# Strassen's seven products in three more matrix products of a two-block model, with another order of the seven and modulation chunks dealt evenly

### What is the reference?

```python
def first_block(x, c, ...):
    cs = jax.nn.silu(c)
    for l in range(DEPTH):                       # DEPTH = 2
        mod = (cs @ ada_w[l] + ada_b[l])...      # 9 vectors of 1024
        h = _rmsnorm(x, norm_g[l, 0]) * (1.0 + mod[:, 0, 1]) + mod[:, 0, 0]
        x = x + 0.5 * mod[:, 0, 2] * _swiglu(h, ffn_w_gate[l, 0], ffn_w_up[l, 0], ffn_w_down[l, 0])
        h = _rmsnorm(x, norm_g[l, 1]) * (1.0 + mod[:, 1, 1]) + mod[:, 1, 0]
        x = x + mod[:, 1, 2] * _mixer(h, w_in[l], conv_w[l], w_conv_out[l], w_attn_out[l], w_o[l], rel_bias)
        h = _rmsnorm(x, norm_g[l, 2]) * (1.0 + mod[:, 2, 1]) + mod[:, 2, 0]
        x = x + 0.5 * mod[:, 2, 2] * _swiglu(h, ffn_w_gate[l, 1], ffn_w_up[l, 1], ffn_w_down[l, 1])

def _mixer(h, w_in, conv_w, w_conv_out, w_attn_out, w_o, rel_bias):
    u = h @ w_in                                 # 1024 x 9728
    q, k, v, cb, cc, ch, g_conv, g_attn = jnp.split(u, splits, axis=-1)
    y_conv = (cb * _causal_dwconv(cc * ch, conv_w)) @ w_conv_out
    ...                                          # three groups of dilated window attention
    merged = jax.nn.sigmoid(g_conv) * y_conv + jax.nn.sigmoid(g_attn) * y_attn
    return merged @ w_o
```

### What was edited?

`qk` chunks 2 to 5, all of `v` and all of `ccch` become seven-product chunks. In `v` the tokens are the stationary operand, so its seven products keep 256 columns. In every seven-product chunk, the feed-forward nets' too, the two products that need no sum come first, one behind the other, and the sums are made in the order in which the others need them. The wait for the whole `mid` ahead of the down projection becomes a wait for each tile; the first weight sums of a stage are made in the stage before it. Modulation chunks move: `up0` 6 to 4, `down0` 0 to 2, `qk` 6 to 3, `v` 0 to 3, `up2` 4 to 2, `down2` 0 to 2; the scale comes ahead of the shift. Ahead of the first logits TensorE waits until all eight PSUM banks are read.

```diff
-    down_fast = lambda src: Linear(4, 2, 44 * P, src, fast=0, x_tile=DT)
+    down_fast = lambda src: Linear(4, 2, 44 * P, src, 2, 0, "mamamm", 0, 1, x_tile=DT)
...
     layer = {
-        "norm0": norm, "up0": up_rms("up", "mmmamamamamamamm" "m"), "down0": down_fast("down"),
+        "norm0": norm, "up0": up_rms("up", "mmmammammammamm"), "down0": down_fast("down"),
         "norm1": norm,
-        "qk": Linear(6, 4, 32 * P, "w_qk", 6, 1, biased=4), "v": Linear(3, 4, 32 * P, "w_v"),
+        "qk": Linear(6, 4, 32 * P, "w_qk", 3, 1, "mmammamam", 2, biased=4, token_sums=4),
+        "v": Linear(3, 4, 32 * P, "w_v", 3, 0, "amamam", 0),
         "logits0": logits,
-        "ccch": Linear(4, 4, 32 * P, "w_ccch"),
+        "ccch": Linear(4, 4, 32 * P, "w_ccch", fast=0, odd=1, u_set=4),
         "logits1": logits,
         "cb": Linear(2, 4, 32 * P, "w_cb"),
...
-        "norm2": norm, "up2": up_rms("up", "mmmamammammammm"), "down2": down_fast("down"),
+        "norm2": norm, "up2": up_rms("up", "mmmmmammmammm"), "down2": down_fast("down"),
...
+                if lin.source == "w_v":
+                    for i in range(lin.depth):
+                        mm = pe.matmul(half(bank_of), right(i), left(0, i), start=(first and i == 0),
+                                       stop=(i == lin.depth - 1), skip_group_check=not first)
+                    return mm
...
 
                 pe.wait_ge(bank_free[x_b], reads(p, x_b, x_free))
-                if block_set and n == 0:
-                    block_set()
-                product(lin, x_b, tile_of(0, 0), block(0, 0), True).then_inc(bank_full[x_b], 1)
-
-                weights_ready(1)
+                product(lin, x_b, tile_of(0, 0), first_block(0), True).then_inc(bank_full[x_b], 1)
+
+                pe.wait_ge(bank_free[z_b], reads(p, z_b, z_free))
+                product(lin, z_b, tile_of(0, 1), first_block(1), True).then_inc(bank_full[z_b], 1)
+
+                weights_ready(2)
+                copied(1)
+                tokens_ready(2)
+                product(lin, x_b, sum_of(1), tokens(1), False).then_inc(bank_full[x_b], 1)
+
                 pe.wait_ge(bank_free[y_b], reads(p, y_b, y_free))
-                if n == 0:
-                    pe.wait_ge(*sums_set(1))
                 product(lin, y_b, sum_of(0), tokens(0), True).then_inc(bank_full[y_b], 1)
 
                 weights_ready(3)
-                copied(1)
-                if n == 0:
-                    pe.wait_ge(*sums_set(3))
-                product(lin, x_b, sum_of(1), tokens(1), False).then_inc(bank_full[x_b], 1)
-
-                pe.wait_ge(bank_free[z_b], reads(p, z_b, z_free))
-                product(lin, z_b, tile_of(0, 1), block(1, 0), True).then_inc(bank_full[z_b], 1)
-
+                copied(2)
+                tokens_ready(3)
+                product(lin, x_b, tile_of(1, 0), tokens(2), False).then_inc(bank_full[x_b], 1)
+
+                weights_ready(4)
                 copied(3)
-                product(lin, x_b, tile_of(1, 0), tokens(2), False).then_inc(bank_full[x_b], 1)
-
-                weights_ready(4)
                 product(lin, y_b, sum_of(2), block(1, 1), False).then_inc(bank_full[y_b], 1)
 
                 copied(4)
-                if n == 0:
-                    pe.wait_ge(*sums_set(4))
+                tokens_ready(4)
                 product(lin, x_b, tile_of(1, 1), tokens(3), False).then_inc(chunk_done[slot], 1)
 
...
             def ffn(up, down, area, ready=None, after=None, rms_of=None):
+                first = up.what.fast
                 linear(up, lambda k, n: h[:, k, :], ready, rms_of=rms_of,
-                       fast=(area, lambda k, t: lambda i: h[:, 4 * k + i, half_of_tokens[t]],
-                             lambda k: (signal["token_sums"], up.of("token_sums", k))))
-                pe.wait_ge(signal["mid"], up.of("mid", up.what.fasts))
-
+                       fast=(area, h_block, lambda k: (signal["token_sums"], up.of("token_sums", k))))
+                if down.what.fast is None:
+                    pe.wait_ge(signal["mid"], up.of("mid", up.what.fasts))
                 linear(down, lambda k, n: mid[:, k, :], after=after,
                        fast=(downs, lambda k, t: lambda i: mid[:, 2 * i + k, half_of_tokens[t]],
-                             lambda k: (signal["mid_sums"], up.of("mid_sums", up.what.also["mid_sums"]))))
-
+                             lambda k: (signal["mid_sums"], up.of("mid_sums", up.what.also["mid_sums"])),
+                             lambda i: (signal["mid"], up.of("mid", max(i - first, 0) + 1))))
...
                 ffn(on("up0"), on("down0"), ups, on("norm0"), rms_of=on("norm0"))
-                linear(on("qk"), lambda k, n: h[:, k, :], on("norm1"), rms_of=on("norm1"))
-                v_product(on("v"))
+                linear(on("qk"), lambda k, n: h[:, k, :], on("norm1"), rms_of=on("norm1"),
+                       fast=(mixer, h_block, lambda k: (signal["token_sums"], on("qk").of("token_sums", k))))
+                linear(on("v"), None, fast=(mixer, h_block))
+                for b in range(BANKS):
+                    pe.wait_ge(bank_free[b], reads(on("v"), b))
                 logits(on("logits0"), 0)
-                linear(on("ccch"), lambda k, n: h[:, k, :])
+                linear(on("ccch"), None, fast=(mixer, h_block))
                 logits(on("logits1"), 1)
...
                 dve.wait_ge(chunk_in[slot], use * 16 + 16)
                 dve.tensor_tensor(s1, a21, a22, ALU.add).then_inc(signal["weight_sums"], 1)
-                dve.tensor_tensor(a21, a11, a21, ALU.subtract).then_inc(signal["weight_sums"], 1)
                 dve.wait_ge(signal["weight_sums"], p.of("weight_sums", 4 * n + 1))
                 dve.tensor_tensor(s2, s1, a11, ALU.subtract).then_inc(signal["weight_sums"], 1)
-                dve.wait_ge(signal["weight_sums"], p.of("weight_sums", 4 * n + 3))
+                dve.tensor_tensor(a21, a11, a21, ALU.subtract).then_inc(signal["weight_sums"], 1)
+                dve.wait_ge(signal["weight_sums"], p.of("weight_sums", 4 * n + 2))
                 dve.tensor_tensor(s4, a12, s2, ALU.subtract).then_inc(signal["weight_sums"], 1)
...
+            def first_weight_sums(p, area, prev):
+
+                weight_sums(p, 0, main_slot(p, 0), area, main_slot(prev, prev.what.chunks - 2))
+
+            def fast_stage(p, area, chunk_end, sums=None, plain=None, tokens=None, prev=None, then=None):
+
...
+
+                for pos, (kind, j) in enumerate(lin.order):
+                    if kind == "ada":
+                        sums(j, 0, p.slot(pos))
+                    elif j < lin.fast - 1:
+                        plain(j, 0, p.slot(pos))
+                    elif j == lin.fast - 1:
+                        tokens()
+                    else:
+                        if j or not prev:
+                            weight_sums(p, j, p.slot(pos), area, twice_before(j))
+                        if j > lin.fast:
+                            chunk_end(j - 1)
+                        elif j:
+                            plain(j - 1, 0, main_slot(p, j - 1))
+                if then:
+                    then()
+                chunk_end(lin.chunks - 1)
...
+                def v_end(j):
+                    part = lambda t, n: vtok[:, t, j * 512 + n * S:j * 512 + (n + 1) * S].rearrange("p (g s) -> p g s", g=2)
+                    quadrants(on("v"), j, mixer, part(0, 0), part(1, 0), part(1, 1))
+
+                fast_stage(on("v"), mixer, v_end, ada_sums(on("v"), 12), prev=on("qk"),
+                           then=lambda: first_weight_sums(on("ccch"), mixer, on("v")))
+                ada_next(on("v"), (gate_cols, *ada_b(1, 2, 3, l)), (new_shift_scale, *ada_b(2, 0, 2, l)))
...
+
+                def conv_input(j):
+                    (x_b, _, x_free), (y_b, _, y_free), _ = on("ccch").what.at[j]
+                    both = mixer.both((j + 1) % 2)
+                    dve.wait_ge(bank_free[x_b], reads(on("ccch"), x_b, x_free) + 1)
+                    dve.wait_ge(bank_free[y_b], reads(on("ccch"), y_b, y_free) + 1)
+                    dve.tensor_tensor(u_t[:, 2 * j:2 * j + 2, :], both[:, 0], both[:, 1], ALU.mult).then_inc(signal["u_set"], 1)
+
+                def ccch_end(j):
+                    if j:
+                        conv_input(j - 1)
+                    both_quadrants(on("ccch"), j, mixer)
+
+                fast_stage(on("ccch"), mixer, ccch_end, prev=on("v"))
+                conv_input(3)
+                dve.wait_ge(signal["u_set"], on("ccch").of("u_set", 4))
...
+SCALE_FIRST = [2, 3, 0, 1, 4, 5]
+LAYER_ADA = [6 * sub + n for sub in range(2) for n in SCALE_FIRST] + list(range(12, 18))
+MIXER_ADA = SCALE_FIRST + list(range(6, 12))
```

More of the change, by code:

```diff
@@ L62, with __init__ @@
 class Linear:
-    def __init__(self, chunks, groups, width, source, adas=0, head=0, order=None, fast=None, **also):
+    def __init__(self, chunks, groups, width, source, adas=0, head=0, order=None, fast=None, odd=0, **also):
```

(137 more changed lines are left out.)

99 lines of the change are left out of this document (51 added, 48 removed).

### What did one profiled run look like?

One profiled execution on the slowest core, in us unless ns is written; L12 is line 12 of the kernel. 1 busy time (PEld: TensorE's weight loads), 2 busy tenths in 40 slices (PEclk: granted clock), 3 DMA queues, 4 the chain that ended last, 5 costly groups with the idle time before them and its releaser, 6 DMA issues.

```text
span 3181.5 us, 64710 instructions
## 1 busy us (share of the span) xinstructions
PE 3024.8 (95%) x27390; PEld 2635.5 (83%) x27391; DVE 1431.4 (45%) x2829; ACT 562.6 (18%) x1326; POOL 15.6 (0%) x27
## 2 busy tenths in 40 slices
PE   5999999999999999999999999996999999999999
PEld 4998888899999888889998778985787678767875
DVE  6863333277486423336755448898321112111212
ACT  1111004121111100312111302135211101110111
POOL 0000000000000000000000000000000000000000
PEclk8999999999999999999999999998999999999999
DMA  7746645355375564535637346822287898889885
GB/s 304 309 181 224 239 159 192 129 209 229 138 291 204 200 259 159 192 133 212 242 134 277 133 160 265 322 116 81 102 322 284 307 357 330 317 312 359 321 310 205
DMA packets 55527, 732.94 MB, mean 230 GB/s; under 512 B 6609, under 2 KB 6793, under 8 KB 10805
## 3 DMA queue, kind: packets, MB, share of 16 engines
q1 hardware_dynamic: 51364, 716.68, 58.7%
q0 software_dynamic: 3984, 13.74, 1.2%
HBM read 729.31 MB, written 4.23 MB: 231 GB/s over the span
## 4 chain that ended last, share of the span: by engine, by line
PE 79%; DMA 12%; DVE 6%; issue 2%; ACT 1%; SPq 0%; DVEq 0%; ACTq 0%
PE psum L791 25%; PE psum L710 22%; PE psum L1265 11%; PE psum L1308 10%; DMA ring<-in_up_dram 4%; PE psum L778 3%; DMA ring<-in_up_e_dram 3%; PE psum L865 3%; DVE ring L1792 2%; DMA ring<-in_w_qk_dram 1%; DMA ring<-in_down_e_dram 1%; PE psum L1289 1%; PE psum L1324 1%; DVE work L1778 1%; DMA ring<-in_ada_dram 1%
## 5 line engine op out<-in xcount | busy, mean ns | idle before, releaser
L791 PE MATMUL psum<-h_t,ring 128*128 128x256 f32 x2944 | 642.8, 380 | 8.2 <-DMA ring<-in_w_qk_dram 5.2
L791 PEld LDWEIGHTS psum<-h_t,ring 128*128 128x128 f32 x2944 | 558.0, 190 | 90.5 <-issue 11.5
L1265 PE MATMUL psum<-h_t,ring 128*64 128x96 f32 x11264 | 470.3, 246 | 10.0 <-DMA ring<-in_up_e_dram 9.7
L1265 PEld LDWEIGHTS psum<-h_t,ring 128*64 128x64 f32 x11264 | 466.5, 137 | 13.0 <-issue 11.9
L710 PE MATMUL psum<-work,ring 128*128 128x128 f32 x2880 | 344.5, 276 | 8.6 <-DVE work L1922 8.6
L710 PEld LDWEIGHTS psum<-work,ring 128*128 128x128 f32 x2880 | 333.5, 193 | 9.3 <-issue 9.3
L1308 PE MATMUL psum<-ring,work 128*96 128x512 f32 x704 | 304.1, 593 | 1.2 <-DMA ring<-in_down_e_dram 1.0
L1792 DVE SCALAR_TENSOR_TENSOR ring<-ring,cond 128x1024 f32<-128x1024 f32 x240 | 279.3, 1220 | 57.3 <-DMA ring<-in_ada_dram 57.3
L710 PE MATMUL psum<-work 128*128 128x128 f32 x2528 | 296.7, 276 | 4.2 <-DVE work L1876 4.2
L791 PE MATMUL psum<-work,ring 128*128 128x256 f32 x1344 | 294.9, 382 | 4.2 <-DVE work L1922 2.6
L710 PEld LDWEIGHTS psum<-work 128*128 128x128 f32 x2528 | 290.2, 193 | 4.3 <-DVE work L1876 4.3
(11 more groups left out here) (375 smaller groups left out, 2449.6 us busy)
## 6 DMA issues: line engine op xcount, KB each, us to landing
ring<-in_up_e_dram SPq DMA_DIRECT2D x64, 2048.0 KB, 7.8
ring<-in_ada_dram SPq DMA_DIRECT2D x60, 2048.0 KB, 7.9
ring<-in_up_dram SPq DMA_DIRECT2D x55, 2048.0 KB, 12.0
ring<-in_down_e_dram SPq DMA_DIRECT2D x32, 1792.0 KB, 8.6
ring<-in_down_dram SPq DMA_DIRECT2D x20, 2816.0 KB, 10.0
ring<-in_up_e_dram SPq DMA_DIRECT2D x32, 1536.0 KB, 8.5
ring<-in_down_e_dram SPq DMA_DIRECT2D x16, 2048.0 KB, 8.3
ring<-in_w_qk_dram SPq DMA_DIRECT2D x12, 2048.0 KB, 9.7
```

Source lines behind the costliest of these rows:

```text
L791: mm = pe.matmul(half(b), w, moving(k, j * lin.groups + m), start=(k == 0), stop=(k == depth - 1))
L1265: mm = pe.matmul(half(b)[lo:hi, 0:width], w[:, lo:hi], h[:, k, 0:width], start=(k == 0), stop=(k == lin.depth - 1))
```

### What were the times without the change?

| | before |
|---|---|
| time, median of 3 runs | 3187.43 us |
| profiled execution | 3183.68 us |
| its span | 3181.5 us |
| TensorE (PE) busy | 3024.8 us, 95% |
| weight loads (PEld) busy | 2635.5 us, 83% |
| VectorE (DVE) busy | 1431.4 us, 45% |
| ScalarE (ACT) busy | 562.6 us, 18% |
| DMA | 732.94 MB, mean 230 GB/s |
| mean granted TensorE clock | 0.987 |

### What happened to the run time?

The edit saved 0.78% of the run time.

The changed kernel takes 3162.97 us (median of 4 runs, 3157.16 to 3167.39) against 3187.39 for the kernel before on the same chip: a ratio of 0.9922, 95% interval 0.9906 to 0.9937, or 24 us faster. The forecast was 3142 us, 45 us faster: the right side, and the time lies within the range, but the forecast gain is nearly twice the measured one.

A forecast was written before the change was run, and what follows sets the result against it. TensorE was taken to bound the kernel where the change acts. A layer gains 5.4 + 9.7 + 2 + 5 + 3.5 - 3 = 22.6 us, two layers 45: about 3142 us, 3120 to 3170 in 8 of 10 cases.

The forecast's parts named there:

- feed-forward parts: Up0 and up2 together 5 us less a layer, the down projections' wait for the last gating 3.5 less; 17.0 in all.
- the mixers: In each layer qk 9.7, ccch 5.4 and v 2 us less, against 3 us of new tails; 28.2 in all.
- TensorE was the limit, and what leaves it comes off the end: In v, ccch and mostly qk TensorE is busy throughout, so instructions removed shorten the kernel if VectorE and the ring keep up.
- Ccch: Four plain chunks of 13.9 us become seven-product chunks of 12.5 us: 5.4 us less a layer.
- Up0: First feed-forward up stage: falls from 117.9 us to up2's level with four modulation chunks, 114.2.
- up2: Second feed-forward up stage of a layer: gains about 1 us.
- the down projection's early start: Most of the 4.3 us that down projections wait for the last gating in a layer goes: 3.5 us less.
- Qk at 9.7 us less a layer: Five plain chunks, 73.6 us, become one plain and four of 12.5, 63.9 us, unhindered because modulation is halved.
- slow side: Four weight sums, queued on VectorE, stand bare before each of 22 new seven-product chunks: 108 us more, 3250; slower given 0.04.
- V at 2 us less: Seven eighths of 41.7 us would save 5.2, but three modulation chunks alternate with v's weights, so only 2 us a layer.
- The tails, 3 us a layer: Logits waiting for v's last adds and copies, and VectorE finishing ccch's last results: about 1.5 us more each.

### Why was the prediction right on the side and forecast nearly twice the gain?

The main cause of the measured outcome: in the first block TensorE was the limit and got less to do and less to wait for, which made that block 32.0 us shorter by the chain of work that ended last; the second block, for which nothing was counted, became 12.0 us longer. Two new waits kept the gain at 24 us. The larger is for a shared PSUM bank: a seven-product chunk writes three of the eight banks, chunk by chunk from the trios (0, 1, 2), (3, 4, 5) and (6, 7, 2), of which the third and the first share bank 2. With the trios cut to the two that share none, and nothing else changed but that, the kernel took 3141.23 us, ratio 0.9835, and all 20.1 us of waits for that bank were gone. The other is v's modulation: with the banks apart and that modulation moved to ccch, the kernel took 3122.2 us against 3190.63 before (ratio 0.9780); as changed it has 0.9922.

The table gives the same by the chains, one profiled execution of each kernel, in us, both layers added up. The last four columns name what was altered in the changed kernel. The forecast counted a gain of 17.0 for the feed-forward parts and 28.2 for the mixers. The profiled execution before lies 3.8 us below that kernel's median, so the gains here add up to less than 24 us.

| | before | changed | banks apart | v's modulation in ccch | both | qk, v and ccch plain |
|---|---|---|---|---|---|---|
| first block, feed-forward parts | 870.5 | 854.9 | 845.9 | 854.9 | 846.8 | 853.6 |
| first block, mixers | 739.6 | 723.2 | 724.9 | 731.3 | 706.4 | 739.1 |
| second block | 1531.1 | 1543.1 | 1526.2 | 1542.5 | 1527.9 | 1543.2 |

The shared bank by itself cost time in the feed-forward nets and the second block; in the mixers, which gained 16.3 of the 28.2 us counted, freeing it paid only together with v. Fewer matmul columns are not the whole gain: from the kernel before to the one with both edits TensorE's busy time fell by 33.6 us (3024.8 to 2991.2) and its idle time by 26.9 (156.7 to 129.8).

- **TensorE was the limit, and what leaves it comes off the end: right.** Ccch was counted at 5.4 us less a layer and went from 55.5 to 50.2. Up0 was counted down to 114.2 and measured 114.2; up2, counted at 1 us less, stayed (114.2 and 114.3). The two feed-forward parts with the down projection's early start were counted at 8.5 us a layer, and shortened the first layer by 5.0 + 2.1 us and the second by 7.6 + 0.9, from head product to head product in the chain. With qk, v and ccch left plain the kernel took 3178.09 us, ratio 0.9948.
- **Qk at 9.7 us less a layer: the mis-sized term.** It measured 3.4 (83.9 to 80.5). The step that failed is that one plain chunk and four of 12.5 us would follow one another unhindered once modulation was halved. The last chunk's second product stood 3.00 us for bank 2: VectorE empties the bank, but in program order it first made the new chunk's four weight sums, 1.22 us each. The prediction named those sums as its slow side and looked for the wait at the third product, which needs them; it did not ask which product reuses a bank that VectorE must empty after them. The new order moved that product from fourth to second, and so took its slack away. With banks apart qk took 75.7, that is 8.2 us less than before, close to the term; 1.25 us of the rest is a wait for the last chunk's weights.
- **V at 2 us less: too much as it stood, and the reason given was the right one.** It measured 0.5 (41.7 to 41.2). With a modulation chunk before each weight chunk, the next weights wait for a slot of the ring until VectorE has summed the modulation in it; the waits for v's weights were 3.8 us in the two layers. With the banks apart v took 44.4: counted from the start of qk, qk ended 4.8 us sooner and v's second weight chunk landed only 1.5 us sooner, with 12.3 us of waits in the two layers. With the modulation in ccch as well it took 36.3, the full seven eighths of 41.7. Moving the modulation alone gave 3173.15 us, ratio 0.9938, no better than the change itself, as ccch then ran into bank 2 and those waits rose from 20.1 to 27.9 us.
- **The second block, not in the sum at all: 12 us lost.** The second block's feed-forward net uses the same seven products, and its chunks land late, with a modulation chunk between every two weight chunks. Its gate and up stage rose from 161.4 to 167.7 us, with 7.9 us of waits for bank 2, and fell to 156.3 with banks apart. It rose in the same way, to 171.1, with the mixers plain, so the mixers do not bring it, and the fall with banks apart shows that the new order brings it through bank 2. The rest of the 12 us lies mostly in the two stages before (`xm` and `z`, 150.3 to 154.8 us), where the waits are for DMA; the other four profiles show 150.8 to 152.3 there, so this part varies with the run and its cause was not settled.
- **The tails, 3 us a layer: about half.** The terms were 1.5 us for the logits, which wait for the last adds and copies of v, and 1.5 for ccch's last results. The logits after v took 5.6 us instead of 4.2, and ccch's tail cost nothing that shows: ccch with its logits fell from 59.7 to 54.9 us.
- **The slow side, four weight sums bare before each new chunk, 3250 us: did not happen in that form.** No wait listed for TensorE in the changed kernel ended with one of these sums; the sums delayed it only through bank 2. In ccch TensorE was busy for all of 50.20 us while VectorE made its sums: where the chunk landed before TensorE was ready, the sums were done by the time the third product needed them.

### What carries over to other kernels?

When an order of products is changed so that one of them comes earlier, list what each product waits for besides its operands: the bank it writes must have been emptied by an engine that works in program order, and what that engine has ahead of the emptying is the price (here four sums of 1.22 us). Here two sets of banks with nothing in common did better than three of which two overlap: 0.9835 against 0.9922. And list every stage that runs the changed code: the second block's net was in no term, and lost 12.0 us. And try two suspected limits together as well as one by one: moving v's modulation alone measured no gain, with the banks apart it took the ratio from 0.9835 to 0.9780.

The Trainium skill, page "Perfetto Trace Analysis", section "Matmuls", says that independent groups of matmuls should rotate through different PSUM banks, so that the emptying of one overlaps the next. These runs agree, with 20.1 us of waits gone once neighbours shared no bank.

### What did the runs show of the hardware that was not expected?

Some waits of TensorE cost more than their own length, because the granted clock was lower behind them. Stretches of the changed kernel right after the 3.00 us wait for bank 2, somewhat later, right after the 2.37 us wait for v's weights, and later (start:end, length, then busy us and instructions by engine; the granted clock is third from the end):

```profile
326.90:329.70 2.80, 2.80 (x16) 2.80 (x17) 0.59 (x2) 0.00 (x0) 0.00 (x0) 0.64 0.96 410
334.00:339.00 5.00, 5.00 (x48) 5.00 (x47) 4.97 (x6) 0.77 (x2) 0.00 (x0) 1.00 0.00 0
354.70:360.10 5.40, 5.40 (x17) 4.49 (x18) 5.37 (x7) 0.38 (x1) 0.00 (x0) 0.68 0.97 410
360.00:368.00 8.00, 8.00 (x39) 7.04 (x38) 7.10 (x12) 1.15 (x3) 0.00 (x0) 1.00 0.51 215
```

The mean is 0.64 and 0.68 of full speed right after the waits, so most of each stretch ran at 1.2 GHz, and 1.00, the 2.4 GHz level, behind them. The first 16 matmuls of v's second chunk took 5.40 us; those of its third chunk, which came without a wait, took 3.62. So this wait of 2.37 us cost about 1.8 us more. Over the whole kernel the same 28110 matmul instructions kept TensorE busy for 3003.9 us, and for 2994.2 once the waits for bank 2 were gone. The Trainium skill, page "TensorE: Matmul & The Clock Gate", section "Part 1: The HAM clock gate (the "warmup" mystery)", says that the array's clock is gated between these two levels by how busy the engine has lately been; these two stretches agree, with 0.64 and 0.68 behind idle time. Not every wait did this: behind the 1.07 us wait at 320.8 us sixteen matmuls took 2.05 us, as against 1.95 in the middle of a chunk. Nor does the length of the wait alone decide it. Two waits for bank 2 in the second block, almost equally long, ahead of the same 16 matmuls:

```profile
1949.76 3.78 PE L728 MATMUL psum<-h_t,ring 128*128 128x128 f32 x16 [3.74 <-DVE work L1949]
...
1995.21 2.05 PE L728 MATMUL psum<-h_t,ring 128*128 128x128 f32 x16 [3.63 <-DVE work L1949]
```

Behind the first the granted clock was 0.50, the 1.2 GHz level, and the matmuls took 3.78 us; behind the second it was 1.00, and they took 2.05. What makes the difference no run here shows.
